# Token rows transposed raw at the start, row roots applied at eviction, and three small loads dropped

### Which function is being tuned?

```python
def rmsnorm(x, g):
    return x * lax.rsqrt(jnp.mean(x * x, axis=-1, keepdims=True) + EPS) * g

def hybrid_layer(h, ...):            # h: 272 tokens (16 meta + 256) x 2048
    xn = rmsnorm(h, g_pre_mix)
    z = xn @ w_in + b_in
    mq, mk, mv, mi, mf, mo, aq, ak, av, ga, gb = split_sections(z)
    hm = mlstm_chunkwise(mq, mk, mv, mi, log_sigmoid(mf))       # 8 heads
    ya = rmsnorm_per_head(hm) * mh_norm * sigmoid(mo)
    yb = swa_sink_attention(aq, ak, av, sinks)                  # 32 heads, window 128
    y = (sigmoid(ga) * (ya @ w_a) + sigmoid(gb) * (yb @ w_b)) @ w_out
    h = h + rmsnorm(y, g_post_mix)
    return h + rmsnorm(conv_ffn(rmsnorm(h, g_pre_ffn), w_up, conv_w, conv_b, w_down), g_post_ffn)
```

### What does the change do?

The token rows are loaded ahead of all weights and transposed raw, before unit 0, into all eight PSUM banks in turn; the roots of all 320 rows are turned to a row by a matmul of ones with a diagonal, and VectorE applies root and gain in one operation as it evicts each of the 16 banks. ScalarE copies the own columns out of the same banks (`x_own`, used for the residual). The first matmuls read the own columns of `xn`; the root behind the fold goes. The mix with the raw token rows takes `probs_rs`, the probabilities times the row roots. GpSimd builds the causal mask and widens the gate weights, of which 16 columns are loaded and not 32. The gates come behind unit 1 (behind unit 4 before).

```diff
-GATES_AT = max(XN_AT) + 2
-TURN_GATES_AT = GATES_AT + 5
+GATES_AT = 1
+TURN_GATES_AT = GATES_AT + 6
...
+        turn_bank = X + ps_acc + ps_fold
...
         @block.sync
-            sp.dma_start(x_own[:], x_own_d).then_inc(x_own_in, 16)
-            load_single(0)
             for c, (s0, n) in enumerate(ROW_PARTS):
                 sp.dma_start(row_part(c, n), x_token_d[s0:s0 + n, :]).then_inc(x_in[c], 16)
+            load_single(0)
             load_single(1)
...
         @block.gpsimd
+            step.did(nc.gpsimd.memset(causal[:], 0.0))
+            step.wait()
+            for c, (s0, n) in enumerate(SEQ_PARTS):
+                nc.gpsimd.affine_select(out=causal[:, c, :], in_=causal[:, c, :], compare_op=ALU.is_ge, fill=NEG, base=Q0 - s0, pattern=[[1, NQ]],
+                                        channel_multiplier=-1).then_inc(causal_ready, 1)
+            nc.gpsimd.memset(w_gate[:, :, 2 * M_HEADS:], 0.0).then_inc(w_gate_ready, 1)
+            pool.wait_ge(w_gate_in_full, 16)
+            nc.gpsimd.tensor_copy(w_gate[:, :, 0:2 * M_HEADS], w_gate_in[:]).then_inc(w_gate_ready, 1)
...
         @block.scalar
-            act.dma_start(w_gate[:], w_gate_d).then_inc(gates_in, 16)
+            act.dma_start(w_gate_in[:], w_gate_d).then_inc(w_gate_in_full, 16)
-            for tile, source in ((causal, causal_d), (b_av, b_av_d), (att_mask, att_mask_d), (sink_rows, sink_rows_d)):
+            for tile, source in ((b_av, b_av_d), (att_mask, att_mask_d), (sink_rows, sink_rows_d)):
                 act.dma_start(tile[:], source).then_inc(masks_in, 16)
...
+            for k in range(KT):
+                act.wait_ge(x_turned, k + 1)
+                nc.scalar.copy(x_own[:, k, :], turn_bank[k % 8][:, Q0:T]).then_inc(own_copied, 1)
...
         @block.vector
-            nc.vector.tensor_tensor(op_x[:], x_own[:], over_tokens(tile_param("g_pre_mix"), NQ), ALU.mult).then_inc(own_ready, 1)
+            for c, (s0, n) in enumerate(ROW_PARTS):
+                dve.wait_ge(root_ready, c + 1)
+                nc.vector.reciprocal(rs_col[0:n, c:c + 1], rs_col[0:n, c:c + 1]).then_inc(rs_col_ready, 1)
+                dve.wait_ge(rs_col_ready, c + 1)
+                dve.wait_ge(const_ready, 6)
+                nc.vector.tensor_scalar(rs_diag[0:n, c, 0:n], ident[0:n, 0:n], rs_col[0:n, c:c + 1], None, ALU.mult).then_inc(diag_ready, 1)
+            dve.wait_ge(rs_turned, 1)
+            nc.vector.tensor_copy(rs_row[:], turn_bank[7][:, 0:TX]).then_inc(rs_ready, 1)
+            dve.wait_ge(rs_ready, 1)
             dve.wait_ge(params_in, 16)
+            for k in range(KT):
+                dve.wait_ge(own_copied, k + 1)
+                nc.vector.scalar_tensor_tensor(xn[:, k, :], turn_bank[k % 8][:, 0:TX], tile_param("g_pre_mix", k, 1), rs_row[:], ALU.mult,
+                                               ALU.mult).then_inc(xn_ready, 1)
...
                 def biased(to, bias):
-                    step.did(nc.vector.tensor_tensor(to, ps, over_tiles(rs_own[:], 4), ALU.mult))
-                    step.wait()
-                    return nc.vector.tensor_tensor(to, to, over_tokens(tile_param(bias, 4 * b, 4), NQ), ALU.add)
+                    return nc.vector.tensor_tensor(to, ps, over_tokens(tile_param(bias, 4 * b, 4), NQ), ALU.add)
...
+                    nc.vector.tensor_scalar(probs_rs[0:n, c, :], probs[0:n, c, :], rs_col[0:n, c:c + 1], None, ALU.mult).then_inc(probs_rs_ready, 1)
...
         @block.tensor
-            operand = {"q": op_x, "aq": op_x, "mo": op_x, "ga": op_x, "gb": op_x, "wb": op_b, "wa": op_a, "wo": op_b, "up": op_x}
+            xn_own = xn[:, :, Q0:T]
+            operand = {"q": xn_own, "aq": xn_own, "mo": xn_own, "ga": xn_own, "gb": xn_own, "wb": op_b, "wa": op_a, "wo": op_b, "up": op_x}
...
                 if u == 0:
-                    pe.wait_ge(own_ready, 1)
+                    pe.wait_ge(xn_ready, KT)
...
+            for c in range(3):
+                pe.wait_ge(x_in[c], 16)
+            for k in range(KT):
+                if k == 7:
+                    pe.wait_ge(diag_ready, 3)
+                    for c, (s0, n) in enumerate(ROW_PARTS):
+                        last = nc.tensor.matmul(turn_bank[7][:, s0:s0 + n], ones[0:n, :], rs_diag[0:n, c, 0:n], start=True, stop=True)
+                    last.then_inc(rs_turned, 1)
+                    pe.wait_ge(rs_ready, 1)
+                if k >= 8:
+                    pe.wait_ge(xn_ready, k - 7)
+                for c, (s0, n) in enumerate(ROW_PARTS):
+                    last = nc.tensor.transpose(turn_bank[k % 8][:, s0:s0 + n], row_part(c, n)[:, k * P:(k + 1) * P], ident[0:n, 0:n])
+                last.then_inc(x_turned, 1)
```

More of the change, by code:

```diff
@@ L50 @@
 ROW_PARTS = ((0, P), (P, P), (2 * P, TX - 2 * P))
-EARLY = 2 * P - Q0
 C_Q, C_K, C_V = 0, 1024, 2048
@@ L134 @@
 SIGMOIDS = [n for n, (name, b, e) in enumerate(BLOCKS) if name in ("mo", "ga", "gb")]
-XN_AT = {1: range(0, KT // 2), 2: range(KT // 2, KT)}
-GATES_AT = max(XN_AT) + 2
-TURN_GATES_AT = GATES_AT + 5
+GATES_AT = 1
+TURN_GATES_AT = GATES_AT + 6
 KEYS_AT = LAST["akv"] + 1
@@ L214, in core_masks @@
     return on, np.concatenate([att, att], axis=0)
[L217 to L223, removed]
 def build_program():
@@ L233, in build_program @@
     params_d = given("params", P, N_PARAMS)
-    w_gate_d, b_gate_d = given("w_gate", P, KT, GATE_COLS), given("b_gate", GATE_ROWS, 1)
+    w_gate_d, b_gate_d = given("w_gate", P, KT, 2 * M_HEADS), given("b_gate", GATE_ROWS, 1)
     b_av_d, sink_rows_d = given("b_av", 1, A_KV * DH), given("sink_rows", 2 * NQ, 2 * ATT_STEPS)
-    x_token_d, x_own_d = given("x_token", TX, D), given("x_own", P, KT, NQ)
-    token_on_d, att_mask_d, causal_d = given("token_on", M_HEADS, 2, T), given("att_mask", 2 * NQ, NK), given("causal", P, 3, NQ)
+    x_token_d = given("x_token", TX, D)
+    token_on_d, att_mask_d = given("token_on", M_HEADS, 2, T), given("att_mask", 2 * NQ, NK)
     out_d = nc.dram_tensor("out", [P, KT, OWN], F32, kind="ExternalOutput").ap()
@@ L287, in build_program @@
         sel = put("sel", [M_HEADS, M_HEADS, NQ], F32, mix_at + 10240)
-        rs_own, rs_col, rs_pick = put("rs_own", [P, NQ]), put("rs_col", [P, 3]), put("rs_pick", [P, NQ])
+        rs_col = put("rs_col", [P, 3])
         q, aq = put("q", [P, M_HEADS, NQ]), put("aq", [P, KT, NQ])
@@ L299, in build_program @@
         u_col, causal = put("u_col", [P, 3, M_HEADS]), put("causal", [P, 3, NQ])
-        probs, biased_scores = put("probs", [P, 3, HQ]), put("biased_scores", [P, 3, HQ])
+        probs = put("probs", [P, 3, HQ])
+        rs_diag = put("rs_diag", [P, 3, P], F32, base[0])
+        probs_rs = put("probs_rs", [P, 3, HQ])
+        rs_row = put("rs_row", [P, TX], F32, base[0])
         em, q_bias, den, r_den = (put(n, [P, HQ]) for n in ("em", "q_bias", "den", "r_den"))
@@ L307, in build_program @@
         keys, v_tok = put("keys", [P, 2, A_KV, NK]), put("v_tok", [P, 2, A_KV * DH])
-        i_pre, f_neg, f_soft, f_pre, b_cum, u_row, u_max = lay(keys_at, i_pre=row, f_neg=row, f_soft=row, f_pre=row,
-                                                               b_cum=row, u_row=row, u_max=row)
+        i_pre, f_neg, f_soft, f_pre, b_cum, u_row, u_max, w_gate_in = lay(
+            keys_at, i_pre=row, f_neg=row, f_soft=row, f_pre=row, b_cum=row, u_row=row, u_max=row,
+            w_gate_in=([P, KT, 2 * M_HEADS], F32))
         b_av, att_mask, sink_rows = put("b_av", [1, A_KV * DH]), put("att_mask", [2 * NQ, NK]), put("sink_rows", [2 * NQ, 2 * ATT_STEPS])
@@ L314, in build_program @@
         wide = ([P, KT, NQ], F32)
-        hm, hm_sq, h_bias, z_a, y, y_sq, h, op_a = lay(x_tok_at, hm=wide, hm_sq=wide, h_bias=wide, z_a=wide, y=wide, y_sq=wide, h=wide, op_a=wide)
+        hm, hm_sq, h_bias, z_a, y, y_sq, h, op_a, r_hm = lay(x_tok_at, hm=wide, hm_sq=wide, h_bias=wide, z_a=wide, y=wide, y_sq=wide, h=wide, op_a=wide,
+                                                              r_hm=([P, HQ], F32))
         z_b, = lay(keys_at, z_b=wide)
-        r_hm = put("r_hm", [P, HQ], F32, mix_at + 24000)
         u_t, c_t, c_u, ge = lay(mix_at + 12000, u_t=([P, 4, NQ], F32), c_t=([P, 2, 4, OWN], F32), c_u=([P, 4, OWN], F32),
@@ L354, in build_program @@
         const_ready, pool_step, vector_step, scalar_step = (sem(n) for n in ("const_ready", "pool_step", "vector_step", "scalar_step"))
-        ss_ready, root_ready, pick_ready, own_turned, rs_ready = (sem(n) for n in ("ss_ready", "root_ready", "pick_ready", "own_turned", "rs_ready"))
-        x_own_in, own_ready, rows_by_act, rows_by_dve, x_turned, xn_even, xn_odd, rs_col_ready = (
-            sem(n) for n in ("x_own_in", "own_ready", "rows_by_act", "rows_by_dve", "x_turned", "xn_even", "xn_odd", "rs_col_ready"))
+        ss_ready, root_ready, diag_ready, rs_turned, rs_ready = (sem(n) for n in ("ss_ready", "root_ready", "diag_ready", "rs_turned", "rs_ready"))
+        x_turned, own_copied, xn_ready, rs_col_ready, causal_ready, w_gate_in_full, w_gate_ready = (
```

(50 more changed lines are left out.)

### Where does the old version spend its time?

One profiled execution on the slowest core, in us unless ns is written; L12 is line 12 of the kernel. 1 busy time (PEld: TensorE's weight loads), 2 busy tenths in 40 slices (PEclk: granted clock), 3 DMA queues, 4 the chain that ended last, 5 costly groups with the idle time before them and its releaser, 6 DMA issues.

```text
span 885.9 us, 10972 instructions; the slowest of 8 cores (881.5 to 885.9 us)
## 1 busy us (share of the span) xinstructions
PE 714.0 (81%) x3947; PEld 285.8 (32%) x3947; DVE 182.2 (21%) x507; ACT 94.5 (11%) x221; POOL 6.6 (1%) x21
## 2 busy tenths in 40 slices
PE   1798999999999999776895966877877777577675
PEld 0354655553433435322232222222222222111022
DVE  0223044322311120021102312221222221000001
ACT  1420013211110000020001100000000000000000
POOL 1000000000000000000000000000000000000000
PEclk9599999999999999989888999899889998755555
DMA  8999999999999999999999999999999999999995
GB/s 231 351 343 345 345 340 341 338 347 329 345 345 344 350 342 348 343 324 348 347 345 348 345 347 340 328 350 349 348 342 347 348 338 330 347 347 346 322 344 203
DMA packets 24823, 298.14 MB, mean 337 GB/s; under 512 B 2999, under 2 KB 3324, under 8 KB 3972
## 3 DMA queue, kind: packets, MB, share of 16 engines
q1 hardware_dynamic: 23984, 296.64, 97.7%
q10 hardware_dynamic: 788, 0.80, 0.4%
HBM read 297.17 MB, written 0.26 MB: 336 GB/s over the span
## 4 chain that ended last, share of the span: by engine, by line
DMA 51%; PE 44%; DVE 2%; issue 1%; ACT 1%; SPq 0%; POOL 0%; DVEq 0%; POOLq 0%; ACTq 0%
DMA raw<-w_pairs 35%; PE ps_acc L1012 25%; DMA raw<-w_singles 16%; PE ps_fold L1084 4%; PE ps_x L1171 3%; PE ps_x L1144 2%; PE ps_x L1048 2%; PE ps_x L1026 2%; PE ps_x L1023 1%; PE ps_x L1112 1%; PE ps_acc L1006 1%; PE ps_x L1185 1%; DVE keys L832 0%; PE ps_x L1205 0%; PE ps_x L1196 0%
## 5 line engine op out<-in xcount | busy, mean ns | idle before, releaser
L1012 PE MATMUL ps_acc<-raw,op_x 128*34 128x512 f32 x1280 | 320.9, 638 | 86.8 <-DMA raw<-w_pairs 58.0
L1012 PEld LDWEIGHTS ps_acc<-raw,op_x 128*34 128x34 f32 x1280 | 75.1, 116 | 268.3 <-issue 266.0
L749 DVE COPY folded_in<-ps_acc 34x512 f32<-34x512 f32 (+2 forms) x59 | 39.9, 677 | 352.6 <-PE ps_acc L1012 252.6
L1009 PE MATMUL ps_acc<-raw,g_op 128*32 128x512 f32 x264 | 58.8, 984 | 35.0 <-DMA raw<-w_singles 28.9
L551 ACT COPY folded_in<-ps_acc 34x512 f32<-34x512 f32 (+2 forms) x59 | 33.3, 565 | 382.2 <-PE ps_acc L1012 282.4
L1084 PEld LDWEIGHTS ps_fold<-fold_two,folded_in 128*128 128x128 f32 x416 | 56.5, 211 | 50.1 <-issue 49.8
L1012 PE MATMUL ps_acc<-raw,op_b 128*34 128x512 f32 x256 | 62.9, 628 | 7.9 <-DMA raw<-w_pairs 7.6
L1084 PE MATMUL ps_fold<-fold_two,folded_in 128*128 128x34 f32 x416 | 62.3, 298 | 1.3 <-DVE folded_in L749 1.3
L1012 PE MATMUL ps_acc<-raw,op_a 128*34 128x512 f32 x128 | 33.4, 664 | 13.4 <-DMA raw<-w_pairs 6.9
L1006 PE MATMUL ps_acc<-raw,p_x 128*34 128x256 f32 x256 | 30.0, 381 | 6.6 <-DMA raw<-w_pairs 4.1
L1009 PEld LDWEIGHTS ps_acc<-raw,g_op 128*32 128x32 f32 x264 | 7.6, 136 | 77.9 <-issue 77.5
(11 more groups left out here) (210 smaller groups left out, 401.4 us busy)
## 6 DMA issues: line engine op xcount, KB each, us to landing
raw<-w_pairs SPq DMA_DIRECT2D x119, 2048.0 KB, 28.9
raw<-w_singles SPq DMA_DIRECT2D x41, 1024.0 KB, 12.3
x_tok<-x_token SPq DMA_DIRECT2D x2, 1024.0 KB, 16.0
raw<-w_singles SPq DMA_DIRECT2D x2, 512.0 KB, 7.2
x_last<-x_token SPq DMA_DIRECT2D x1, 512.0 KB, 20.3
x_own<-x_own SPq DMA_DIRECT2D x1, 272.0 KB, 5.1
params<-params ACTq DMA_DIRECT2D x1, 265.0 KB, 5.3
w_gate<-w_gate ACTq DMA_DIRECT2D x1, 256.0 KB
```

Of the source, the lines that this page charges most:

```text
L749: nc.vector.tensor_copy(folded_in[64:64 + r, n % 2, 0:width], ps_acc[n % 2][64:64 + r, 0:width]).then_inc(evac_down, 1)
L1009: last = nc.tensor.matmul(acc[OWN * kk:OWN * (kk + 1), :], g_op[:, k, :], w_k, start=(q_ == 0), stop=(q_ == per - 1))
L1012: last = nc.tensor.matmul(acc[64 * half:64 * half + NQ, :], operand[name][:, k, :], w_k, start=(k < 2), stop=(k >= KT - 2))
```

### How long did it take before?

| | before |
|---|---|
| median of 3 runs | 889.99 us (889.41 to 929.94) |
| the profiled execution's own time | 887.58 us |
| its span on the slowest core | 885.9 us (cores 881.5 to 885.9) |
| PE busy | 714.0 us, 81% |
| VectorE, ScalarE busy | 182.2 us, 94.5 us |
| queue q1, share of 16 DMA engines | 97.7% |
| chain that ended last | DMA 51%, PE 44% |
| a pair of units, issue to landing | 28.9 us (median of 119) |

### What was predicted before the run?

The prediction took the kernel to be bound by its transfers, 297 MB read at 336 GB/s. Its terms summed as 890.0 - 1.4 - 0.3 = 888.3 us; it predicted 888.2 us, range 885.3 to 890.8 us.

### Faster or slower?

Run time stayed within half a per cent, down by 0.17%.

| | changed kernel | kernel before |
|---|---|---|
| median | 887.94 us (886.65 to 921.84, 19 runs) | 889.46 us (887.64 to 932.07, 19 runs) |
| ratio | 0.9983, 95% interval 0.9977 to 0.9990 | 1 |
| profiled execution's own time, span | 888.45 us, 886.5 us | 887.58 us, 885.9 us |

The change brings 1.5 us (889.46 - 887.94), clear of noise and far under 2%. Some executions have one or two dies (four cores each) at a lower clock and end some 34 to 43 us later; they stand in the medians and ranges of this table, but in no ratio and in no time further down, save that the cores of their other die count where a mean over dies is given. The two profiled executions are single ones, and the changed kernel's happens to be the longer, so their spans are not the comparison.

The account below looks back on a forecast made before the run.

Parts of the forecast that it names:

- the weight stream binds, and the gain is the bytes that go: Whole span: transfers bind, 297 MB at 336 GB/s; compute at the start counts only if the weight stream runs dry.
- The size of that term: Loads at the start: own columns, causal mask and half the gate weights go, 0.46 MB at 336 GB/s, 1.4 us less.
- A few tenths more: Loads at the start: the bytes removed are short rows, so a further gain may come, 0.3 us in the sum.
- the late first unit stays off the path: Start: unit 0 waits for sixteen evictions, starts near 37 us, two units end near 44 us; TensorE no further behind.
- slots had some 7 us to spare: Weight ring: slots and token rows hold 15.2 MB, reached near 51 us; first reused slot free some 7 us earlier.
- The way to the other side: Start: evictions serialised with copies and transposes take twice as long, units end past 54 us, stream stops 4 us; about 892 us.

Follow-up runs that it names:

- the seven loads: The changed kernel with the own columns loaded seven times (1.95 MB) behind unit 1, into tiles nobody reads then: 892.16 us against 886.60 us for the unaltered changed kernel.

### Why was the prediction right?

The forecast was 888.2 us (its own sum gives 888.3 us), and 887.94 us were measured.

- **That the weight stream binds, and the gain is the bytes that go: right, and this is the main cause.** The change reads 0.47 MB less (297.17 to 296.70 MB), and the kernel became 1.5 us faster (889.46 to 887.94 us). With those bytes alone taken away from the kernel before, its order and its work kept, it took 887.70 us against 889.11 us, a ratio of 0.9986, the very ratio of the whole change on the same chip (887.80 us); on another chip the ratio was 0.9984. With the same bytes loaded again in the changed kernel the ratio was 1.0004, though there a later first unit has a share. With 1.95 MB more to load the changed kernel took 5.6 us longer.
- **The size of that term, 1.4 us from 0.46 MB at 336 GB/s: right.** Between 40 and 440 us the cores stream 343 GB/s, which makes it 1.35 us. The Trainium skill ("DMA: Bandwidth & Descriptors", Specifications) gives about 358 GB/s as the limit of HBM for one core; by that figure it would be an estimated 1.3 us. The trace agrees within 5%, and its own rate decides.
- **"A few tenths more" for short rows, taken as 0.3 us: plausible in size, not shown by itself.** Loading 1.95 MB more in rows of 2176 bytes cost 3.5 us a MB and not the 2.9 us of the stream's rate; 0.46 MB at the difference of 0.6 us is 0.3 us. Other costs of the seven loads are not excluded, and the gains measured (1.5 us, and 1.3 us on another chip) are too uncertain to tell 1.4 from 1.7 us.
- **That the late first unit stays off the path: right for this change.** The estimate was a start near 37 us and the second unit's end near 44 us; they came at 35.1 and 41.2 us. The step had counted 3 us for turning the roots and 0.6 us for each eviction. The last root was earlier than thought (19.2 us and not 24 us) for two reasons (on the slowest cores): the last token rows landed 7.1 us earlier than before (16.7 and not 23.8 us) and not 3.9 us, and ScalarE took them up at once, where in the kernel before it had first scaled other rows in place, until 25.5 us. The step had not counted that scaling as gone.
- **That slots had some 7 us to spare, within which lateness is free: not borne out, without harm here.** This was the step that failed. The forecast let the stream stop only when the second unit ended past 51 us. With idle work on VectorE the first unit came some 6 us later than in the changed kernel, and the second was still done by 47.4 us on every core; yet the ratio was 0.9995, where the bytes alone had given 0.9984 on the same chip. With unit 0 loaded first the first unit came some 4 us later, and the kernel took 889.28 us against 887.80 us. The runs show a cost of about 1 us where the step had none. Neither is complete by itself: the idle work changes nothing but the lateness, yet its interval overlaps that of the bytes alone; each of the four executions with unit 0 first was slower than each of the four of the changed kernel beside it, yet it changes the order of the queue too. With the idle work next to nothing is lost at the ring's first turn (336 and 337 GB/s in the two stretches of 10 us from 40 us on, 0.2 us in all). The rate is lower between 110 and 160 us, 330 against 340 GB/s with the idle work and 339 against 343 GB/s with unit 0 first; the changed kernel has 341 against 342 GB/s there. Why the rate falls is open. A thinner queue is not enough: the kernel before has pairs that land 9.4 us after their issue, and moves 342 GB/s in the same stretch.
- **The way to the other side, evictions twice as slow: did not come.** They took 0.55 us and went at the 0.91 us of the transposes that refill the banks; the forecast of 892 us for that case was worked out from the stopping ring and was not tried.

What stays open, besides the cause of the lower rate, is the other part of the loss with unit 0 first. Of the 1.7 us between the slowest cores of that kernel and of the changed one (887.4 and 885.7 us), 0.5 us are found on the mean of all cores (884.7 and 884.2 us), and the lower rate between 110 and 160 us makes the same 0.5 us. The remaining 1.2 us are the slowest core lying further behind the others, 2.7 us behind the mean and not 1.5 us; why was not isolated.

### What carries over to other kernels?

Where the DMA engines are full from the first microseconds to the last, a change is worth first of all its bytes divided by the streaming rate, and work saved elsewhere gave nothing that could be measured: 0.46 MB gave 1.5 us of 889. Free slots at the ring's first turn did not make lateness at the start free: 4 to 6 us of it cost about 1 us. The time from issue to landing alone does not show such a cost (9.4 us went with the full rate in one kernel, 11.4 us with a lower one in another), so compare the rate by stretches, and over all cores. The slowest core and the mean of the cores can move by different amounts (1.7 and 0.5 us with unit 0 first); read both. To test such a small gain, take the suspected bytes out of the old kernel alone, with a control on the same chip: one kernel's fastest execution was 895.20 us on one chip and 886.96 us on another, more than five times the effect.

### What was unexpected of the hardware?

- The rate of the stream fell while the queue was not empty. With the first unit late, 311 GB/s were moved on the slowest core between 120 and 130 us with a DMA share of 0.99, though no pair landed earlier than 11.4 us after its issue and a pair takes about 6.1 us at 343 GB/s. The kernel before moved 347 GB/s there on its slowest core, with pairs landing as early as 10.1 us after their issue. The cause is open.
- Rows of 2176 bytes cost 3.5 us a MB, against 2.9 us at the stream's rate. The Trainium skill ("DMA: Bandwidth & Descriptors", Why small descriptors are slow (HBM only)) names a fixed overhead of about three beats for each packet, which for 68 beats would be an estimated 4%; the excess measured here is some 20%, of which other costs of those loads are not split off.
- The granted clock of the changed kernel's record is 1.00 (2.4 GHz) between 20 and 40 us, but a pair of transposes takes 0.69 us there, as long as in the kernel before at a recorded 0.50 (1.2 GHz). The durations speak for the lower level; why the record shows the higher one stays open. It has no share in the result, as the stream was full in both.
